# The routing chain of a mixture-of-experts layer, rewritten on VectorE and TensorE

## The diff under test

The logits are scaled and biased in one operation per block, the first three once the third block's logits are done, and the last block's logits lie in another bank. Two operations on the ranks move ahead of a wait for TensorE. Two copies from integers to floats go, and the comparisons read the integers. The token's number was summed from two parts on VectorE behind TensorE's products; now TensorE sums both parts into the same columns, by sixteen products of 24 columns in place of eight of 48. The index arithmetic behind them has three operations instead of five, and semaphores are raised by the operations themselves. The dummies ahead of the table's products are 14 instead of 20.

```diff
@@ -71,8 +71,8 @@
         tok_lo = sb("tok_lo_and_tables", 8)
         table_out = tok_lo[:, 1:7]
         eps = tok_lo[:, 7:8]
-        tok_lo = tok_lo[:, 0:1]
-        tok_hi = sb("tok_hi", 2 * NB)
+        tok = sb("tok", 4 * NB)
+        tok = tok[:, :].rearrange("p (a m) -> p a m", m=2)
         slot0 = sb("slot0", NE)
         over0 = sb("over0", NE)
         bounds = sb("bounds", 8)
@@ -331,6 +331,12 @@
 
             return (4, 0, 4, 0)[b] if l == 0 else (6, 6, 6, 2)[b]
 
+        def logit_out(l, b):
+
+            if b == NB - 1:
+                return bank(raw_bank(l, b))[:, 0:36]
+            return bank(LOGIT_BANK[l])[:, b * 36:(b + 1) * 36]
+
         def out_bank(b, half):
 
             return bank(7) if b < NB - 1 else bank(2 + half)
@@ -648,8 +654,8 @@
             io = dict(allow_small_or_imprecise_dtypes=True)
             link(g.iota(col128[:, :], [[1, P]], base=0, channel_multiplier=0, **io))
             link(g.iota(col32[:, :], [[1, 32]], base=0, channel_multiplier=0, **io))
-            link(g.iota(tok_lo[:, :], [[0, 1]], base=0, channel_multiplier=1, **io))
-            link(g.iota(tok_hi[:, :], [[1, 2 * NB]], base=-int(EMPTY) // P, channel_multiplier=0, **io))
+            link(g.iota(tok[:, :, 0], [[0, 2 * NB]], base=0, channel_multiplier=1, **io))
+            link(g.iota(tok[:, :, 1], [[P, 2 * NB]], base=-int(EMPTY), channel_multiplier=0, **io))
             link(g.iota(slot0[:, :], [[TILE, NE]], base=0, channel_multiplier=0, **io))
             link(g.iota(over0[:, :], [[-TILE, NE]], base=NE * TILE - TILE, channel_multiplier=0, **io))
             link(g.iota(bounds[:, :], [[TILE, 8]], base=TILE, channel_multiplier=0, **io))
@@ -1379,11 +1385,13 @@
             def route(l):
                 lgt = rt["lgt"].rearrange("p (b c) -> p b c", b=NB)
                 n = 1 + 2 * l
-                dve.wait_ge(s_lg, NB * (l + 1))
-                dve.wait_ge(s_rs, stat(n, NB - 1))
-                link(tt(lgt, bank(LOGIT_BANK[l])[:, 0:144].rearrange("p (b c) -> p b c", b=NB),
-                        bc(rstd[:, n * NB:(n + 1) * NB], 2, [P, NB, 36]), ALU.mult))
-                link(tt(lgt, lgt, bc(r_bias[:, l * 36:(l + 1) * 36], 1, [P, NB, 36]), ALU.add))
+                for b in range(NB):
+                    if b in (0, NB - 1):
+                        dve.wait_ge(s_lg, NB * l + max(b, NB - 2) + 1)
+                        dve.wait_ge(s_rs, stat(n, max(b, NB - 2)))
+                    ins = ve.scalar_tensor_tensor(lgt[:, b, :], logit_out(l, b), rstd[:, n * NB + b:n * NB + b + 1],
+                                                  r_bias[:, l * 36:(l + 1) * 36], ALU.mult, ALU.add)
+                link(ins)
 
                 def first_max(src, n, mx, eq, tmp, mi, hot):
 
@@ -1429,41 +1437,35 @@
                 link(tt(rt["ovc"][0:NE, :], rt["cnt"][0:NE, :].to_broadcast([NE, 8]), bounds[0:NE, :], ALU.is_gt))
                 link(ve.tensor_reduce(rt["ovs"][0:NE, :], rt["ovc"][0:NE, :], AX, ALU.add))
                 ve.tensor_copy(rt["ovB"][0:NE, :], rt["ovs"][0:NE, :].to_broadcast([NE, P])).then_inc(s_r5, 1)
-                dve.wait_ge(s_r6, l + 1)
-
-                link(ve.scalar_tensor_tensor(rt["B"], bank(7)[:, 0:NE], float(TILE), over0[:, :], ALU.mult, ALU.add))
                 rank = bank(5)[:, 0:128]
                 v3 = lambda ap: ap.rearrange("p (b e) -> p b e", b=NB)
                 ve.tensor_scalar(rt["ge"], rank, float(TILE), None, ALU.is_ge)
-                link(tt(v3(rt["A"]), v3(rank), bc(slot0[:, :], 1, [P, NB, NE]), ALU.add))
+                tt(v3(rt["A"]), v3(rank), bc(slot0[:, :], 1, [P, NB, NE]), ALU.add)
+                dve.wait_ge(s_r6, l + 1)
+
+                link(ve.scalar_tensor_tensor(rt["B"], bank(7)[:, 0:NE], float(TILE), over0[:, :], ALU.mult, ALU.add))
                 link(tt(v3(rt["ge"]), v3(rt["ge"]), bc(rt["B"], 1, [P, NB, NE]), ALU.mult))
                 link(tt(rt["A"], rt["A"], rt["ge"], ALU.add))
                 link(tt(rt["pS"].rearrange("p (c n) -> p c n", c=2), rt["O"].rearrange("p (c n) -> p c n", c=2),
                         bc(rt["A"], 1, [P, 2, 128]), ALU.mult))
                 link(ve.tensor_reduce(rt["sl"], rt["pS"].rearrange("p (a e) -> p a e", e=NE), AX, ALU.add))
                 link(ve.tensor_copy(rt["sli"], rt["sl"]))
-                ve.tensor_single_scalar(rt["pmi"], rt["sli"], P - 1, ALU.bitwise_and)
-                link(ve.tensor_single_scalar(rt["pci"], rt["sli"], 7, ALU.logical_shift_right))
-                ve.tensor_copy(rt["pm"], rt["pmi"])
-                link(ve.tensor_copy(rt["pc"], rt["pci"]))
+                ve.tensor_single_scalar(rt["pm"], rt["sli"], P - 1, ALU.bitwise_and)
+                link(ve.tensor_single_scalar(rt["pc"], rt["sli"], 7, ALU.logical_shift_right))
                 dve.wait_ge(s_pbs, 1)
                 OA = rt["OA"].rearrange("p (a n) -> p a n", a=8)
                 OCh = rt["OCh"].rearrange("p (a n) -> p a n", a=8)
                 OC = rt["OC"].rearrange("p (a m n) -> p a m n", a=8, m=2)
                 link(tt(OCh, bc(col32[:, 0:PAIRS], 1, [P, 8, PAIRS]), bc(rt["pc"], 2, [P, 8, PAIRS]), ALU.is_equal))
-                tt(OC[:, :, 0, :], OCh, bc(tok_lo[:, :], 2, [P, 8, PAIRS]), ALU.mult)
-                tt(OC[:, :, 1, :], OCh, bc(tok_hi[:, :], 2, [P, 8, PAIRS]), ALU.mult)
-                link(tt(OA, bc(col128[:, :], 1, [P, 8, P]), bc(rt["pm"], 2, [P, 8, P]), ALU.is_equal))
-                dve.sem_inc(s_r7, 1)
+                tt(OC, bc(OCh, 2, [P, 8, 2, PAIRS]), bc(tok, 3, [P, 8, 2, PAIRS]), ALU.mult)
+                tt(OA, bc(col128[:, :], 1, [P, 8, P]), bc(rt["pm"], 2, [P, 8, P]), ALU.is_equal).then_inc(s_r7, 1)
 
                 dve.wait_ge(s_r8, l + 1)
-                link(ve.tensor_scalar(rt["tge"], bank(4)[:, PAIRS:2 * PAIRS], float(P), EMPTY, ALU.mult, ALU.add))
-                link(tt(rt["tabf"], rt["tge"], bank(4)[:, 0:PAIRS], ALU.add))
-                ve.tensor_copy(scatter_at[:, :], rt["tabf"])
-                link(ve.tensor_scalar(rt["tge"], rt["tabf"], float(SEQ), None, ALU.is_ge))
-                link(ve.scalar_tensor_tensor(gather_at[:, 0:PAIRS], rt["tge"], -float(SEQ), rt["tabf"],
-                                             ALU.mult, ALU.add))
-                dve.sem_inc(s_tab, 1)
+
+                link(ve.tensor_scalar(rt["tge"], bank(4)[:, 0:PAIRS], float(SEQ) - EMPTY, -float(SEQ), ALU.is_ge, ALU.mult))
+                ve.scalar_tensor_tensor(gather_at[:, 0:PAIRS], bank(4)[:, 0:PAIRS], EMPTY, rt["tge"], ALU.add, ALU.add)\
+                  .then_inc(s_tab, 1)
+                ve.tensor_scalar(scatter_at[:, :], bank(4)[:, 0:PAIRS], EMPTY, None, ALU.add)
 
                 incl = rt["nst"]
                 tb = rt["tabc"].rearrange("p (m e) -> p m e", m=MAX_OVER)
@@ -1621,7 +1623,7 @@
                 pe_.wait_ge(s_rxa, NB * l + b + 1)
                 pe_.wait_ge(s_rxv, NB * l + b + 1)
                 for k in range(KD):
-                    ins = mm(bank(LOGIT_BANK[l])[:, b * 36:(b + 1) * 36], rx[b % 2][:, k, :], w_route[:, k, :],
+                    ins = mm(logit_out(l, b), rx[b % 2][:, k, :], w_route[:, k, :],
                              start=(k == 0), stop=(k == KD - 1))
                 ins.then_inc(s_lg, 1)
 
@@ -1894,12 +1896,13 @@
                 ins.then_inc(s_r4, 1)
                 pe_.wait_ge(s_r5, l + 1)
                 mm(bank(7)[:, 0:2 * NE], rt["ovB"][0:NE, :], prefix[:, :], start=True, stop=True).then_inc(s_r6, 1)
-                keep_warm(20, bank(4))
+                keep_warm(14, bank(4))
                 pe_.wait_ge(s_r7, l + 1)
                 OA = rt["OA"].rearrange("p (a n) -> p a n", a=8)
-                OC = rt["OC"].rearrange("p (a n) -> p a n", a=8)
+                OC = rt["OC"].rearrange("p (a m n) -> p a m n", a=8, m=2)
                 for a in range(8):
-                    ins = mm(bank(4)[:, 0:2 * PAIRS], OA[:, a, :], OC[:, a, :], start=(a == 0), stop=(a == 7))
+                    for m in range(2):
+                        ins = mm(bank(4)[:, 0:PAIRS], OA[:, a, :], OC[:, a, m, :], start=(a + m == 0), stop=(a + m == 8))
                 ins.then_inc(s_r8, 1)
 
             def experts(l):
```

More of the change, by code:

```diff
@@ L114, in build @@
         last_weight = TMP[:, 5960:5968]
-        gather_now = sb("gather_now", 1, I32)
-        scatter_now = sb("scatter_now", 1, I32)
+        rows_now = sb("rows_now", 2, I32)
+        gather_now, scatter_now = rows_now[:, 0:1], rows_now[:, 1:2]
         spill_t = sb("spill", 64)
@@ L390, in build @@
         take("O", 256); take("Ob", 128, BF16); take("sE", 4); take("p1", 4); take("sl", 8); take("sli", 8, I32)
-        take("pmi", 8, I32); take("pci", 8, I32); take("pm", 8); take("pc", 8); take("cnt", 1); take("ovc", 8)
+        take("pm", 8, I32); take("pc", 8, I32); take("cnt", 1); take("ovc", 8)
         take("ovs", 1); take("ovB", 128, BF16); take("B", 32); take("ge", 128); take("A", 128); take("pS", 256)
```

(2 more changed lines are left out.)

## The program it belongs to

```python
def hierarchical_moe(xn, w_rg, b_rg, w_re, b_re, w_gate, w_up, w_down):
    lg = jnp.einsum('bsd,dg->bsg', xn, w_rg) + b_rg              # 4 group logits
    g_sel = jnp.argmax(lg, axis=-1)
    pg_sel = jnp.max(jax.nn.softmax(lg, axis=-1), axis=-1, keepdims=True)
    g_hot = jax.nn.one_hot(g_sel, 4)
    le = jnp.einsum('bsd,dge->bsge', xn, w_re) + b_re            # 4 x 8 expert logits
    top_v, top_i = lax.top_k(jnp.sum(le * g_hot[..., None], axis=2), 2)
    pe = jax.nn.softmax(top_v, axis=-1) * pg_sel
    w_in_group = jnp.sum(jax.nn.one_hot(top_i, 8) * pe[..., None], axis=-2)
    combine = g_hot[..., None] * w_in_group[:, :, None, :]
    y = jnp.zeros_like(xn)
    for g in range(4):
        h = silu(einsum('bsd,edf->bsef', xn, w_gate[g])) * einsum('bsd,edf->bsef', xn, w_up[g])
        y = y + einsum('bsef,efd->bsd', h * combine[:, :, g, :, None], w_down[g])
    return y
```

## Where the time went without the edit

| | us |
|---|---|
| median of 3 runs (lowest, highest) | 880.19 (879.9, 880.45) |
| profiled execution, its own time | 879.57 |
| its span in the trace | 877.8 |
| TensorE (PE) busy | 789.9 (90%) |
| VectorE (DVE) busy | 250.1 (28%) |
| ScalarE (ACT) busy | 244.9 (28%) |
| GpSimd (POOL) busy | 99.4 (11%) |
| last logits of layer 0 to the transposes of its first pair | 302.8 to 326.7 |
| last logits of layer 1 to the transposes of its first pair | 608.8 to 630.1 |

### One profiled run, no edit

The page is one execution under the profiler, slowest core; times in us unless marked ns, Lnnn a source line. Parts: engine busy times, 40 slices in busy tenths (PEclk is TensorE's granted clock), DMA queues, the critical chain, the costliest instruction groups (busy, mean ns, idle before and its releaser), DMA issues.

```text
span 877.8 us, 10307 instructions
## 1 busy us (share of the span) xinstructions
PE 789.9 (90%) x3974; PEld 377.2 (43%) x3981; DVE 250.1 (28%) x565; ACT 244.9 (28%) x587; POOL 99.4 (11%) x165
## 2 busy tenths in 40 slices
PE   7999999999999989997887888899899998797975
PEld 6544544455555643333332333397433333232321
DVE  1012328566462361111010111454511111111106
ACT  4321436554344411212111111364112111111111
POOL 2000000000002510211001101040111111101000
PEclk9999999999999999999898999999999999899998
DMA  7996130300002959999999999998599999999986
GB/s 258 251 348 235 51 96 1 97 1 1 1 1 74 423 200 336 417 420 421 419 422 419 419 409 401 359 421 356 231 367 419 418 419 421 422 419 415 411 312 250
DMA packets 75968, 258.09 MB, mean 294 GB/s; under 512 B 28049, under 2 KB 29585, under 8 KB 55952
## 3 DMA queue, kind: packets, MB, share of 16 engines
q1 hardware_dynamic: 66992, 241.16, 70.0%
q0 software_dynamic: 8928, 16.27, 5.0%
HBM read 247.44 MB, written 26.21 MB: 312 GB/s over the span
## 4 chain that ended last, share of the span: by engine, by line
PE 75%; DMA 8%; DVE 6%; issue 4%; SPq 3%; ACT 3%; DVEq 0%; POOLq 0%
PE ps L1916 22%; PE ps L1642 11%; PE ps L1930 10%; PE ps L1794 6%; DMA rest<-in_w_exp_down_dram 5%; PE ps L1607 3%; PE ps L1910 3%; PE ps L1707 3%; PE ps L1850 2%; PE ps L1719 2%; PE ps L1862 2%; SPq L450 2%; PE ps L2049 2%; PE ps L1624 2%; DMA norm<-expert_rows 2%
## 5 line engine op out<-in xcount | busy, mean ns | idle before, releaser
L1916 PE MATMUL ps<-w_pair,tmp 128*64 128x512 f32 x704 | 172.0, 644 | 38.4 <-issue 25.4
L1916 PEld LDWEIGHTS ps<-w_pair,tmp 128*64 128x64 f32 x704 | 56.2, 147 | 140.5 <-issue 127.2
L1642 PE MATMUL ps<-w_pair,norm 128*128 128x512 f32 (+1 forms) x256 | 98.9, 546 | 0.4 <-ACT norm L821 0.4
L1106 DVE TENSOR_TENSOR tmp<-tmp,ps 128x256 f32<-128x256 f32 (+1 forms) x34 | 13.8, 407 | 290.2 <-ACT tmp L991 290.2
L991 ACT ACTIVATE tmp<-ps 128x256 f32<-128x256 f32 x32 | 12.3, 385 | 266.8 <-PE ps L1916 266.8
L1930 PE MATMUL ps<-w_pair,tmp 128*64 128x512 f32 x336 | 76.7, 598 | 3.1 <-ACT tmp L994 2.0
L1916 PE MATMUL ps<-norm,tmp 128*64 128x512 f32 x320 | 72.5, 606 | 5.2 <-issue 3.1
L1642 PEld LDWEIGHTS ps<-w_pair,norm 128*128 128x128 f32 x256 | 48.4, 191 | 47.5 <-issue 44.6
L678 POOL DMA_INDIRECT expert_rows<-tmp x30 | 30.1, 1003 | 327.5 <-DVE tmp L1509 327.5
L1794 PE MATMUL ps<-w_pair,norm 128*128 128x512 f32 x128 | 58.0, 593 | 0.0
L986 ACT ACTIVATE tmp<-ps,gains 128x128 f32<-128x128 f32 x128 | 36.6, 369 | 61.6 <-PE ps L1910 61.6
(11 more groups left out here) (248 smaller groups left out, 835.2 us busy)
## 6 DMA issues: line engine op xcount, KB each, us to landing
w_pair<-in_w_exp_gate_dram SPq DMA_DIRECT2D x44, 1024.0 KB, 19.2
w_pair<-in_w_exp_up_dram SPq DMA_DIRECT2D x44, 1024.0 KB, 24.4
w_pair<-in_w_exp_down_dram SPq DMA_DIRECT2D x38, 1024.0 KB, 23.6
rest<-in_w_exp_down_dram SPq DMA_DIRECT2D x22, 1024.0 KB, 23.7
norm<-in_w_exp_gate_dram SPq DMA_DIRECT2D x20, 1024.0 KB, 21.8
norm<-in_w_exp_up_dram SPq DMA_DIRECT2D x20, 1024.0 KB, 24.0
w_pair<-in_w_in_dram SPq DMA_DIRECT2D x4, 2048.0 KB, 13.1
norm<-expert_rows SPq DMA_DIRECT2D x16, 512.0 KB, 8.2
```

Of the source, the lines that this page charges most:

```text
L1642: ins = mm(bank(4 + i % 4)[:, 0:n], xT[:, k, b * P:(b + 1) * P], w[:, k, :], start=(k == 0), stop=(k == KD - 1))
L1916: ins = mm(bank(2)[64 * a:64 * a + 64, :], xgT[:, k, 64 * a:64 * a + 64], gu[w][:, a, :, k * FE:(k + 1) * FE], start=(k == 0), stop=(k == ...
```

## On the chip

Change in run time: -0.28%.

The changed kernel takes 877.38 us (median; 876.08 to 880.06), the kernel before beside it 879.88 us (878.69 to 882.12): the ratio is 0.9972, 95% interval 0.9962 to 0.9982, so 2.5 us less, with an interval of 1.6 to 3.3 us. The profiled execution of the changed kernel took 878.53 us by its own time, with a span of 876.8 us.

A forecast was written before the change was run, and what follows sets the result against it. The chain of waits from last logits to first expert pair was taken to bound the kernel: 0.47 + 1.2 - 0.3, about 1.3 us a layer, 2.6 us in two, giving 877.7 us, range 876.4 to 879.8.

The forecast's parts named there:

- What bounds the stretch: Between last router logits and first expert pair in both layers: no weight stream can hide a delay, so savings reach the end.
- Logits, 0.47 us a layer: After the last logits: two operations of 0.32 + 0.02 us become one of about 0.2 us, saving 0.47 us.
- The dummies, 1.2 us a layer: Ahead of the table's products, near 1.2 GHz: 14 dummies take about 4.9 us, 1.2 us less than 20.
- VectorE's part, 0.6 us: Rank tests move into a 0.3 us wait, copies of 0.28 us vanish; OA ends about 0.6 us sooner after the wait.
- Sixteen table products instead of eight, 0.3 us: At the token table on TensorE: sixteen products instead of eight add about 0.3 us.
- The index arithmetic behind the table, put at nothing: After the table: shorter index arithmetic is off the path, since gathers landed before the 46 dummies ended; layer 1 slack some 2 us.
- The way to the other side: Low clock reaches dummies behind the table: 9 more at 0.43 instead of 0.22 us cost 1.9 us a layer, 881.4 us.

## Looking back

### Why the prediction was right, and where it was not

**The main cause.** The change gains 2.5 us (ratio 0.9972, interval 0.9962 to 0.9982) because the way from the last router logits to the table's products is shorter in both layers, and everything behind follows it. At the full clock VectorE's chain is this way. By the traces it is 0.40 us shorter ahead of the product that hands it the spill counts and 0.91 us shorter behind it, and the added table products take 0.19 us: 1.1 us a layer, 2.2 us in two. Where the low clock falls on the dummies ahead of the table, the dummies are the way, and 14 of them are 1.3 us shorter than 20. The whole change but with 20 instead of 14 dummies had the same ratio, 0.9971 (0.9958 to 0.9984); the kernel before with only the dummies cut to 14 had 1.0002 (0.9985 to 1.0019). So the gain comes in the main from VectorE's part. What the cut of the dummies adds is not clear of noise; these intervals leave room for about 1.4 us (an estimate).

**What bounds the stretch: right.** The prediction said that nothing hides a delay here, since the next weights wait for the first pair. In the changed kernel with 30 and 26 dummies behind the table instead of 46 and 34, the two routings were shorter by 3.78 and 1.28 us in the trace, 5.1 us together, and the kernel by 3.6 us by medians and 5.3 us by ratios: the shortening reached the end. In all six traces it is 221.1 to 221.5 us from layer 1's first transposes to its last sixteen products with gate and up weights, however long the routing was.

**Logits, 0.47 us a layer: nearly right.** The prediction let one operation over 36 columns replace two of 0.32 us. It took 0.25 to 0.26 us, not the 0.2 us of its small neighbours, so the saving is 0.40 us (VectorE's stretch 7.15 to 6.75 us). In layer 0 of the changed kernel's trace only 0.05 us of it was left, because the low clock made the 20 dummies right behind the logits take 6.17 us; VectorE waited 0.28 us for the products behind them.

**The dummies, 1.2 us a layer: the step that failed.** The prediction put this saving down to 14 dummies ending sooner than 20 at a low clock, with VectorE ending nearly together with them. It took the low clock for a property of that stretch. The traces show that it moves: the granted clock was 0.55 from 310.2 us in the kernel before, and 1.00 there in the changed one, where the low stretch lay at 302.6 to 306.6 us (0.58). At the full clock 14 dummies take 3.20 us and TensorE waits 1.35 us for VectorE. Then the chain on VectorE is the whole of the stretch: from the product that hands it the counts to the table's products it measured 5.59 us with the old chain (kernel before with 14 dummies) and 4.68 us with the new one, 0.9 us less. At the low clock 20 dummies held the table until 6.14 or 6.15 us after that product, with the old chain and with the new one. Where it fell on 14 they took 4.88 us, the 4.9 us of the prediction, and held the table to 4.85 us. So six dummies fewer are a safeguard against the low clock: with the new chain they save 1.3 us (6.15 - 4.85) in a layer in which it falls on them, and nothing otherwise. In the profiled executions of the kernel before and of the changed one the low clock lay on these dummies before and not after, so the table's products started 1.46 us sooner (6.14 to 4.68). That is above the 1.2 us predicted, and 0.55 us of it is the clock (6.14 - 5.59).

In the executions profiled here, of six kernels, the low stretch lay on the second dummies of both layers in one, of layer 0 alone in one, of layer 1 alone in two, and on the first dummies of layer 0 in two. That it is the execution and not the program shows in the changed kernel with 14 and with 20 dummies ahead of the table: up to 310 us both run the same instructions, and the first dummies of layer 0 took 6.17 us in the one and 4.48 us in the other. The Trainium skill, "TensorE: Matmul & The Clock Gate", Part 1, says that the activity watch behind the clock runs freely and is not reset by a kernel's start, so that the moment of a change differs from run to run. The traces agree, with these 6.17 and 4.48 us.

**VectorE's part, 0.6 us: too small.** The prediction let two operations on the ranks move into a wait of 0.3 us and two copies of 0.28 us go. Both operations ran inside the wait, which they lengthened by only 0.03 us: from the product with the counts to the first multiplication of the ranks it was 0.99 us before (310.25 to 311.24) and is 0.48 us now (310.02 to 310.50), so 0.51 us and not 0.3. The copies gave 0.28 us, as predicted (2.33 to 2.05 us from there to OC's first comparison). The two operations on OC made into one, and the semaphore raised by OA itself, gave about 0.06 us each. The sum is 0.91 us, the 0.9 us above.

Narrow operations cost nearly as much as wider ones: a float32 tensor_tensor took 0.16 us for 4 columns, 0.19 us for 32, 0.36 us for 192, and 1.22 us for the 1024 of OA, which writes bfloat16. The Trainium skill, "VectorE: DVE Perf Modes", section on the TRN2 errata, gives (N + 151) / 0.96 ns for a float32 tensor_tensor of N columns. For 4 and 32 columns this makes 161 and 191 ns, an estimate; the trace agrees, with 0.16 and 0.19 us. Taking an operation out of the chain is worth more than making it narrower.

**Sixteen table products instead of eight, 0.3 us: somewhat high.** They take 0.55 to 0.57 us where the eight took 0.36 to 0.38 us: about 0.19 us more.

**The index arithmetic behind the table, put at nothing: right.** It is 0.6 us shorter (from VectorE's first operation on the table to the gather 1.35 us instead of 1.93 in layer 0), but the first pair waited for the dummies. Even with 16 of the 46 taken away in layer 0 the transposes had no wait for the gather; in layer 1 with 26 instead of 34 they had one of 0.29 us.

**The sum.** Predicted were 1.3 us a layer and 2.6 us in all; the terms themselves, 0.47 + 1.2 - 0.3, make 1.37 and 2.7 us. Measured in the pair of traces were 1.31 us in layer 0 (0.05 + 1.46 - 0.20) and 1.66 us in layer 1 (0.40 + 1.46 - 0.20), 2.97 in all, and 2.5 us by the medians. The wrong source of the 1.2 us and the too small share of VectorE offset each other, so the nearness of 2.6 to 2.5 us is in part luck. The way to the other side, a low clock reaching into the dummies behind the table, was not seen: 46 of them took 9.93 or 9.94 us in every trace that has all of them, 0.216 us each.

### What to carry to other kernels

Where one engine is kept busy with dummies in front of a wait, ask two questions: when does the other engine arrive, and when do the dummies end at the lower clock. If they end later than the partner arrives in that case, cut them; it costs nothing at the full clock, and it is a safeguard, not a gain that each run shows. A serial chain of small VectorE operations is shortened by whole operations: move those whose inputs are there into a wait, drop conversions, and let one operation do the last block's work alone. Look at what holds the next stage before the tail of a chain is tuned: here 46 and 34 dummies behind the table hid its tail entirely, and taking 16 and 8 of them away was worth more than the whole change (3.6 us by medians).

### What the runs showed of the hardware that was not expected

The low granted clock, about half, is not tied to a place in the program. Twenty dummies of the same form took 4.48 us at the full clock, 6.17 or 6.18 us where the low stretch fell on them, and 5.74 us in one execution where part of it lay ahead of them, and its place differed between executions and between the two layers of one execution. The stretch behind the routing also differs between executions by some 2 us: from the first pair of layer 1 to the end of the span it was 247.7 us in the kernel before and with only its dummies cut, 249.4 with only its logits changed, 249.4 and 248.0 with the new routing and 14 or 20 dummies, and 249.6 with fewer dummies behind the table. It does not go with the change, and it is what hid a part of the gain in the traces of the two kernels. It goes with the clock at one place: the last sixteen products with gate and up weights took 3.65 us (granted clock 1.00) in the three executions of 247.7 to 248.0 us and 5.30 or 5.35 us (0.68) in the three of 249.4 to 249.6 us. They begin 221.1 to 221.5 us behind the first pair's transposes in all six, when their weights are in, and from there to the end of the span it was 26.4 to 26.6 us in the first three and 28.1 us in the others. A low stretch right ahead of them, in the kernel before (5.35 us for the sixteen products at 845.50), was absorbed: the wait for weights behind it was 0.34 us instead of some 2.2 us.
